# Moving operands stored by even and odd tokens, with another order of state loads and another beginning, in a two-layer decoder step

**Profiler page.** The page is one execution under the profiler, slowest core; times in us unless marked ns, Lnnn a source line. Parts: engine busy times, 40 slices in busy tenths (PEclk is TensorE's granted clock), DMA queues, the critical chain, the costliest instruction groups (busy, mean ns, idle before and its releaser), DMA issues.

```text
span 1498.6 us, 28596 instructions
## 1 busy us (share of the span) xinstructions
PE 1471.1 (98%) x11806; PEld 1400.8 (93%) x11806; DVE 841.6 (56%) x969; ACT 659.2 (44%) x675; POOL 144.5 (10%) x269
## 2 busy tenths in 40 slices
PE   8999999999999999999999999999998999999998
PEld 7999999999677999999999999999986789999998
DVE  6555445456456665555465554554664566655543
ACT  5444346434236454443454444463341554544432
POOL 1000000242232000000000000003432300000000
PEclk9999999999999999999999999999999999999999
DMA  8555454687697455554555544547868935555452
GB/s 289 168 168 164 155 171 157 221 275 237 220 330 247 142 168 169 168 162 157 159 168 168 168 161 155 181 151 247 270 202 284 310 132 169 169 162 159 154 174 85
DMA packets 240928, 284.66 MB, mean 190 GB/s; under 512 B 8096, under 2 KB 223456, under 8 KB 240832
## 3 DMA queue, kind: packets, MB, share of 16 engines
q1 hardware_dynamic: 219136, 212.48, 44.4%
q0 software_dynamic: 21216, 69.49, 13.9%
q10 hardware_dynamic: 480, 1.34, 0.2%
HBM read 275.02 MB, written 8.26 MB: 189 GB/s over the span
## 4 chain that ended last, share of the span: by engine, by line
PE 88%; DMA 4%; ACT 3%; DVE 2%; issue 2%; POOLq 1%; POOL 0%; SPq 0%; ACTq 0%; DVEq 0%
PE ps L780 26%; PE ps L782 25%; PE ps L781 25%; PE ps L945 3%; DMA attn_s<-in_state_ret 2%; PE ps L1032 2%; PE ps L955 2%; ACT w_hi L518 1%; DVE w_lo L1330 1%; DMA kv<-in_cache_k 1%; POOLq L458 1%; PE ps L931 1%; DMA gain_rows<-in_g_ffn 0%; DMA kv<-in_cache_v 0%; PE ps L1133 0%
## 5 line engine op out<-in xcount | busy, mean ns | idle before, releaser
L780 PE MATMUL ps<-h_hi,w_hi 128*128 128x288 f32 x2112 | 638.3, 302 | 1.6 <-DVE w_lo L1330 0.8
L781 PE MATMUL ps<-h_hi,w_lo 128*128 128x288 f32 x2112 | 623.9, 295 | 0.0
L782 PE MATMUL ps<-h_lo,w_hi 128*128 128x288 f32 x2112 | 622.3, 295 | 0.0
L1330 DVE TENSOR_TENSOR w_lo<-raw,w_hi 128x2048 fp32r<-128x2048 f32 (+1 forms) x195 | 438.2, 2247 | 265.8 <-ACT w_hi L518 265.8
L518 ACT ACTIVATE w_hi<-raw 128x2048 fp32r<-128x2048 f32 (+1 forms) x195 | 366.4, 1879 | 399.6 <-PE ps L782 399.5
L780 PEld LDWEIGHTS ps<-h_hi,w_hi 128*128 128x128 f32 x2112 | 397.1, 188 | 22.7 <-issue 20.6
L781 PEld LDWEIGHTS ps<-h_hi,w_lo 128*128 128x128 f32 x2112 | 398.1, 189 | 0.6
L782 PEld LDWEIGHTS ps<-h_lo,w_hi 128*128 128x128 f32 x2112 | 398.5, 189 | 0.0
L782 PE MATMUL ps<-arena,w_hi 128*128 128x288 f32 x704 | 208.6, 296 | 0.0
L780 PE MATMUL ps<-arena,w_hi 128*128 128x288 f32 x704 | 208.3, 296 | 0.0
L781 PE MATMUL ps<-arena,w_lo 128*128 128x288 f32 x704 | 205.5, 292 | 0.0
(11 more groups left out here) (217 smaller groups left out, 1318.8 us busy)
## 6 DMA issues: line engine op xcount, KB each, us to landing
raw<-in_w_ffn SPq DMA_DIRECT2D x103, 1024.0 KB, 5.3
raw<-in_w_in SPq DMA_DIRECT2D x44, 1024.0 KB, 6.8
kv<-in_cache_k POOLq DMA_DIRECT2D x128, 256.0 KB, 3.8
kv<-in_cache_v POOLq DMA_DIRECT2D x128, 256.0 KB, 4.9
raw<-in_w_ffn SPq DMA_DIRECT2D x32, 896.0 KB, 4.9
raw<-in_w_o SPq DMA_DIRECT2D x8, 1024.0 KB, 5.2
attn_s<-in_state_ret SPq DMA_DIRECT2D x8, 512.0 KB, 10.1
out<-attn_s SPq DMA_DIRECT2D x8, 512.0 KB, 7.7
```

Source lines behind the costliest of these rows:

```text
L780: pe.matmul(out, w, x, start=start, stop=False)
L781: pe.matmul(out, wl, x, start=False, stop=False)
L782: return pe.matmul(out, w, xl, start=False, stop=stop)
L1330: dve.tensor_tensor(w_lo[:, at, 0:n], raw[:, at, 0:n], w_hi[:, k % 2, 0:n].bitcast(F32), ALU.subtract)\
```

**Timings so far.**

- median of 3 runs: 1501.31 us (1499.09 to 1503.3)
- profiled execution: 1500.42 us, span 1498.6 us
- TensorE busy: 1471.1 us, 11806 matmuls
- VectorE, ScalarE, GpSimd busy: 841.6, 659.2, 144.5 us
- granted TensorE clock, mean: 0.993 of 2.4 GHz
- HBM read, written: 275.02 MB, 8.26 MB

**Computes.**

```python
def swiglu(x, w1, w3, w2):
    return (jax.nn.silu(x @ w1) * (x @ w3)) @ w2

# per layer, D_MODEL = 1024, D_FF = 2816
x = x + 0.5 * swiglu(rmsnorm(x, g_ffn1), w1_ffn1, w3_ffn1, w2_ffn1)
h = rmsnorm(x, g_mix)
z = h @ w_in                     # 1024 x 5632
...                              # q and k norms
oa = attend(qa, ka, va)          # block-sparse attention, 8 heads x 64; the sample group reads 8 x 8 cache pages
o_r, s_new = retain(qr, kr, vr)  # retention, 4 heads x 128 x 128; the sample group has a state for each of 8 sequences
...                              # group norm, gate
merged = jax.nn.sigmoid(gate_a) * (oa @ w_pa) + jax.nn.sigmoid(gate_r) * (o_r @ w_pr)
x = x + merged @ w_o
x = x + 0.5 * swiglu(rmsnorm(x, g_ffn2), w1_ffn2, w3_ffn2, w2_ffn2)
```

**Patch.** The moving operands of all weight products are stored with the even tokens in the first half of a row of 288 and the odd tokens in the second (`halves`, `turns`), and `triple` reads the two halves in turns, so the matmul sees the tokens in their old order. The copies and subtractions that write these operands have strided inputs for it. State 0 has a place of its own, and loads and stores of the states have another order; projection slab 0 is split earlier on ScalarE. At the beginning the sample rows are padded with zeroes to full tiles, the first gain has its own tile, and the first weight split comes ahead of the first scaled copy. At the end the last block of 256 columns is two of 128, and 24 matmuls whose result nobody reads, with moving operands in eight patterns, are added after the last transposes.

```diff
+def halves(x):
+    return x.rearrange("p c (a b) -> p c a b", a=2)
+
+def turns(x):
+    return x.rearrange("p c (b a) -> p c a b", a=2)
...
-                        last = act.activation(h_hi[:, c, :], xT[:, c, :], ACT.Copy, scale=gain(of, g0 + c))
+                        last = act.activation(halves(h_hi[:, c:c + 1, :]), turns(xT[:, c:c + 1, :]), ACT.Copy, scale=gain(of, g0 + c))
...
-                    act.activation(hid_hi[:, ds(i * 2, 2), :], hid_f[:, buf], ACT.Copy).then_inc(hid_hi_done.sem, 1)
+                    act.activation(halves(hid_hi[:, ds(i * 2, 2), :]), turns(hid_f[:, buf]), ACT.Copy).then_inc(hid_hi_done.sem, 1)
...
-                    dve.tensor_tensor(hid_lo[:, at, :], hid_f[:, buf], hid_hi[:, at, :].bitcast(F32), ALU.subtract).then_inc(hid_done.sem, 1)
+                    dve.tensor_tensor(halves(hid_lo[:, at, :]), turns(hid_f[:, buf]), halves(hid_hi[:, at, :].bitcast(F32)), ALU.subtract).then_inc(hid_done.sem, 1)
...
+            def in_turns(x):
+                return x.rearrange("p (a b) -> p b a", a=2)
+
             def triple(out, w, wl, x, xl, start, stop):
 
+                x, xl = in_turns(x), in_turns(xl)
                 pe.matmul(out, w, x, start=start, stop=False)
                 pe.matmul(out, wl, x, start=False, stop=False)
                 return pe.matmul(out, w, xl, start=False, stop=stop)
...
-        state = attn_s[:, 0:2048].rearrange("p (a b e) -> p a b e", a=2, b=8)
+        states = [attn_s[:, at:at + 1024].rearrange("p (b e) -> p b e", b=8) for at in (0, 1024)]
+        first_state = z[:, ZGA + 4:ZN, :].rearrange("p c t -> p (c t)")[:, 0:1024].rearrange("p (b e) -> p b e", b=8)
+        state = (first_state, states[0], states[1], states[0])
...
-                for m in range(18):
+                for m in range(17):
                     z_slab(m)
-
+                load_state(0)
+                z_slab(17)
+                sp.wait_ge(sm_tr.sem, sm_tr.after(layer, 2))
+                load_state(1)
+                z_slab(18)
+                load_state(2)
+                store_state(0)
+                z_slab(19)
+                store_state(1)
+                sp.wait_ge(state_stored[1].sem, state_stored[1].after(layer, 1))
+                load_state(3)
...
-                    rows = P if t < 2 else TS
-                    last = pe.transpose(ps[:, c, t * P:t * P + rows], stage[0:rows, t, c * P:(c + 1) * P], ident[0:rows, 0:rows])
+                    last = pe.transpose(ps[:, c, t * P:(t + 1) * P], stage[:, t, c * P:(c + 1) * P], ident)
...
+Y_COLS = ((0, 256), (256, 512), (512, 768), (768, 896), (896, 1024))
...
             rows_out(DP - 1)
+            rows_out(DP)
+
+            def unread(moving):
+                for n in range(3):
+                    pe.matmul(ps[:, 4 + n % 2, 0:T], w_hi[:, 0, 0:P], moving, start=True, stop=True, skip_group_check=True)
+
+            row = w_hi[:, 0, 512:512 + T]
+            for run in (2, 4, 8, 16, 48):
+                unread(row.rearrange("p (a b r) -> p b a r", a=2, r=run))
+            unread(row.rearrange("p (a b) -> p b a", a=4))
+            unread(row.rearrange("p (a b) -> p b a", a=18))
+            unread(w_hi[:, 0, 512:832].rearrange("p (a b) -> p a b", a=2)[:, :, 0:T // 2])
```

More of the change, by code:

```diff
@@ L220, in trunk @@
         stage = over("stage", [P, 3, D_MODEL], F32, 0)
+        first_rows = over("first_rows", [P, P], F32, 24 * chunk)
         y_rows = kv[:, :, :, :].rearrange("p s j n -> p (s j n)")[:, 0:3 * D_MODEL].rearrange("p (t d) -> p t d", t=3)
@@ L289, in trunk @@
         kv_stored = signal("kv_stored", 4, 0, 16)
-        state_loaded = [signal(f"state_loaded{s}", 2, 0, 16) for s in range(2)]
-        state_stored = [signal(f"state_stored{s}", 2, 0, 16) for s in range(2)]
+        state_loaded = [signal(f"state_loaded{h}", 1, 0, 16) for h in range(H_R)]
+        state_stored = [signal(f"state_stored{h}", 1, 0, 16) for h in range(H_R)]
         state_p_stored = signal("state_p_stored", 1, 0, 16)
@@ L333, in trunk @@
         first_tr, gains_done, zeroed = signal("first_tr"), signal("gains_done"), signal("zeroed")
+        rows_zeroed, gain_zeroed, first_gain_tr = signal("rows_zeroed"), signal("gain_zeroed"), signal("first_gain_tr")
+        last_half = signal("last_half")
         y_tr, y_act, y_dve, y_stored = signal("y_tr"), signal("y_act"), signal("y_dve"), signal("y_stored", 1, 0, 16)
@@ L344, in trunk @@
         v_pages = cache_v.rearrange("l n p h d -> (l n) p (h d)")
+        n_first = C_AT["ones"][0] + C_AT["ones"][1]
         block = ctx.enter_context(nc.Block())
@@ L373, in up_slabs @@
                             load(layer, 0, first + s, up[f][s], (0, KC), 0)
-                    sp.wait_ge(gains_loaded.sem, 16 * 8)
+                    sp.wait_ge(gains_loaded.sem, 16 * 9)
                     with sp.Fori(0, UP_PAIRS // 2) as t:
@@ L384, in _ @@
                 up_slabs(0, UP1)
+                if layer == 0:
+                    sp.dma_start(const[:, n_first:], consts[:, n_first:]).then_inc(consts_loaded.sem, 16)
                 down_slabs(0, DOWN1)
@@ L398, in load_state @@
                     src = state_ret[ds(layer, 1), :, h, :, :].rearrange("l b d e -> d (l b) e")
-                    sp.dma_start(state[:, h % 2], src).then_inc(state_loaded[h % 2].sem, 16)
+                    sp.dma_start(state[h], src).then_inc(state_loaded[h].sem, 16)
                 def store_state(h):
@@ L403, in store_state @@
                     sp.dma_start(state_sample[ds(layer, 1), :, h, :, :].rearrange("l b d e -> d (l b) e"),
[L404 to L409, removed]
-                for m in range(18):
-                    z_slab(m)
+                                 state[h]).then_inc(state_stored[h].sem, 16)
+                for m in range(17):
+                    z_slab(m)
+                load_state(0)
[9 more added lines that the diff above has]
+                load_state(3)
+                z_slab(20)
+                store_state(2)
+                z_slab(21)
                 sp.wait_ge(state_p_read.sem, state_p_read.after(layer, 1))
@@ L435, in _ @@
                 down_slabs(1, DOWN2)
-            for i in range(DP):
-                cols = slice(i * CW, (i + 1) * CW)
+            for i, (a, b) in enumerate(Y_COLS):
                 sp.wait_ge(y_act.sem, i + 1)
-                sp.dma_start(y_prompt[0, :, cols].rearrange("(t p) d -> p t d", p=P), y_rows[:, 0:2, cols]).then_inc(y_stored.sem, 16)
+                sp.dma_start(y_prompt[0, :, a:b].rearrange("(t p) d -> p t d", p=P), y_rows[:, 0:2, a:b]).then_inc(y_stored.sem, 16)
                 sp.wait_ge(y_dve.sem, i + 1)
[L441 to L444, removed]
+                sp.dma_start(y_sample.rearrange("b s d -> (b s) d")[:, a:b], y_rows[0:TS, 2, a:b]).then_inc(y_stored.sem, 16)
+            sp.wait_ge(y_stored.sem, 16 * 2 * len(Y_COLS))
+            for h in range(H_R):
+                sp.wait_ge(state_stored[h].sem, state_stored[h].after(DEPTH, 0))
             sp.wait_ge(state_p_stored.sem, 16 * DEPTH)
@@ L449, in _ @@
         def _(pool):
+            pool.memset(first_rows[:, :], 0.0).then_inc(gain_zeroed.sem, 1)
             pool.dma_start(pages[:, :], page_table.rearrange("(o b) n -> o (b n)", o=1)).then_inc(pages_loaded.sem, 16)
             pool.wait_ge(pages_loaded.sem, 16)
-            pool.wait_ge(gains_loaded.sem, 16 * 8)
+            pool.wait_ge(gains_loaded.sem, 16 * 9)
             for layer in range(DEPTH):
@@ L492, in _ @@
         def _(act):
[L494 to L497, removed]
+            act.dma_start(const[:, 0:n_first], consts[:, 0:n_first]).then_inc(x_loaded.sem, 16)
+            act.wait_ge(gain_zeroed.sem, 1)
+            act.dma_start(first_rows[0:DEPTH * KC, :], g_ffn1.rearrange("l (c p) -> (l c) p", p=P)).then_inc(first_gain.sem, 16)
+            act.dma_start(stage[0:TS, 2, :], x_sample.rearrange("b s d -> (b s) d")).then_inc(x_loaded.sem, 16)
             for (row, n), arr in zip(G_PARTS, (g_ffn1, g_mix, g_ffn2, gn_gain, gn_bias)):
                 act.dma_start(gain_rows[DEPTH * row:DEPTH * (row + n), :], arr.rearrange("l (c p) -> (l c) p", p=P))\
-                    .then_inc((gains_loaded if row else first_gain).sem, 16)
+                    .then_inc(gains_loaded.sem, 16)
             for (row, n), arr in zip(G_PARTS[5:], (g_q, g_k)):
@@ L503, in _ @@
                     act.dma_start(gain_rows[DEPTH * row:DEPTH * (row + 1), half * D_A:(half + 1) * D_A], arr).then_inc(gains_loaded.sem, 16)
-            act.dma_start(const[:, n_first:], consts[:, n_first:]).then_inc(consts_loaded.sem, 16)
+            act.wait_ge(zeroed.sem, 2)
+            act.activation(mx[:, 0:1], small[:, 0, 0:1], ACT.Copy)
             def rows_out(i):
                 act.wait_ge(y_tr.sem, i + 1)
-                act.activation(y_rows[:, 0:2, i * CW:(i + 1) * CW], ps[:, 2 * (i % 2), :].rearrange("p (t d) -> p t d", t=2), ACT.Copy).then_inc(y_act.sem, 1)
+                a, b = Y_COLS[i]
```

(84 more changed lines are left out.)

12 lines of the change are left out of this document (removed).

**Forecast.** TensorE, busy for 98% of the span, sets the end. From 1501 us: 92 off for the read, 5 back for DMA waits, 5 off for states, 2 off for start and last block, 2 added: 1409, said 1410 (1378 to 1502).

**After the run.** Run time went down by 7.1%.

The changed kernel takes 1394.17 us (median of 4 runs, 1392.51 to 1398.17) against 1500.2 us in the same session, a ratio of 0.9295 (95% interval 0.9269 to 0.9321): 106 us less. The 1500.2 us are the median of four runs of the kernel before, one more than in its own table. The profiled execution has a span of 1390.8 us and a mean granted clock of 1.000 (0.993 before).

The account below looks back on a forecast made before the run.

Parts of the forecast that it names:

- The main cause: the read of the moving operand: Weight-helper products: a four-byte moving read falls short of the array; the new read saves 10 ns each, 92 us.
- The reason for it: Moving read of the weight products: addresses of following columns 576 bytes apart spread the reads so that they keep up.
- What is given back: Two slices with cache pages, DMA at eight and nine tenths: about 5 us of the gain comes back as waits.
- The small terms: States, start, split last block and unread products: 5, 2 us off, 2 us added; alone they leave about 1,495 us.
- the states' wait: Retention product: state 0's own room and earlier loads remove most of its 5.9 us wait, summed as 5 us.
- The start and the end: Start and split last block give some 2 us; the 24 unread products at the end cost 1 to 2 us.
- a read that gets slower: Rival, weight products: the read gains from neighbours, so 133 ns grows by 30 ns, about 1,770 us; slower 0.23.

**Why the prediction was right, and where it was not.**

The forecast was 1410 us (1378 to 1502); the time came out at 1394.17 us.

**The main cause: the read of the moving operand, right.** The kernel got faster mainly because each of its 9,216 weight products of 288 columns takes TensorE 122.5 ns instead of 132.8 at the full clock, once its moving operand is read in turns from two halves. I had taken the 13 ns above the 120 that 288 columns take at 2.4 GHz for a read that falls behind the array, and had forecast 10 ns back; 10.3 came. With the read in turns put alone into the kernel before, it took 1418.36 us, ratio 0.9452: 82 of the 106 us.

**The reason for it, only half right.** I had said that reads 576 bytes apart spread better. The distance is not the reason: with columns read in turns from places 16 bytes apart the kernel took 1418.06 us, the same. In unread products at the end, every alternation from 16 to 6144 bytes apart took 122.5 ns, neighbours 131 ns, alternation 8 bytes apart 131 ns, and the 16-byte one begun 8 bytes off 132 ns; every second word took 254 ns. These times fit an engine that fetches columns with two readers in turns, each of which loses time when its next word lies in another group of 16 bytes. Neighbours give each reader two words a group, alternation over 16 bytes gives it four. The two readers are inferred from the times; nothing in the trace names them. And the count of words is not the whole price. Among the 24 unread products of the changed kernel, runs of two words taken alternately from two places took 185 ns and words from four places 288 bytes apart 153 ns, though by the same count each reader has one word a visit, as in the 254 ns. Runs of four words taken alternately, two words a visit, took 136 to 147 ns and not 131. What sets those prices stays open; the kernel's own read doesn't hang on it.

At the lower of the two clocks the same neighbours take 240 ns, just 288 columns at 1.2 GHz: there the fetch adds nothing.

The Trainium skill's page "SBUF — State Buffer", section "Door 1: The DMA port swizzle", says that accesses within one 16-byte line run at full rate if there are at least two of them, that each step to a new line is paid for, and that fp32 may be strided by up to four elements for free. The 16 bytes agree with the patterns here. But neighbours, four words a line or two for each supposed reader, took 131 ns against 122.5, and a stride of two, which still hits each line twice, took 254 ns; so for the moving operand the measurement decides against the free stride.

The Trainium skill's page "TensorE: Matmul & The Clock Gate", section "Wait — 56ns, not 53.3ns?", gives columns / 2.4 GHz plus about 2.5 ns for back-to-back matmuls. The trace agrees for reads in turns of 288 and 512 columns (122.5 and 216 ns), is 3 ns above it for 256 in turns (112 ns), and does not agree for neighbours of four bytes (131 and 230 ns for 288 and 512).

**What is given back: too small, and in the wrong place.** 10.3 ns times 9,216 are 95 us; the kernel got 82. I had set 5 us for longer waits on the DMA of cache pages. (The row of DMA shares before has eight or nine tenths in five slices behind the first, not in two.) That step failed: between the changed kernel with reading and storing put back to natural order and the changed kernel itself, TensorE's waits for cached keys grew from 0.2 to 2.1 us, but those for cached values fell from 3.1 to 0.7. What grew were waits for the other engines: for the weight remainder from 0.8 to 3.1 us, for ScalarE's squares in the norm of q and k from 0.2 to 1.8, for VectorE's copies of cached keys from 2.0 to 2.8, and some smaller ones. All waits of TensorE together went from 10.2 to 16.3 us, 6 of the 13 us. That these are chains of other engines whose length didn't shrink with the products is a reading of the rows and was not tested. The other 7 us were not taken apart.

**The small terms, mis-sized.** I had given the states, the beginning, the last block and the unread products 5 us together; with the read put back to natural order the kernel took 1476.27 us, ratio 0.9835, 24 us less. Two steps failed. First, I priced the states' wait at its own 5.9 us and overlooked the clock behind it: after each of the four waits of 2.35 to 3.51 us (in each of the two layers one for the first state load and one for the first projection slab) TensorE ran for some microseconds at half its clock, 1.2 GHz. A mean clock of 0.993 over 1498.6 us means, as an estimate, 10.5 us lost, and the changed kernel has 1.000. With only the states' places and order changed the kernel took 1488.88 us, 9.8 us less by the ratio. Second, I left out the earlier split of the first projection slab entirely, although 6.2 us of waits without a named releaser stood in the same view of waits: ScalarE split that slab only after copies that themselves waited for TensorE. That part alone gave 11.6 us (1488.15 us). The start and the end came out small, as forecast: with the read put back, the first weight product starts 1.7 us sooner (13.87 us instead of 15.58), and from the start of the last one to the end of the span it is 5.5 us before and 5.4 us after, so the split last block and the 24 unread products about cancel. The three parts add up to 23 of the 24 us.

That the sum came within 16 us is partly luck, for the two errors had opposite signs: 5 us too much from the read, net of what is given back, and 19 us too little from the rest. The read and the rest add up: 82 + 24 = 106 us. I had given 0.23 to a read that gets slower, 163 ns a product and 1770 us. That didn't happen, as this alternation leaves each supposed reader a run of neighbouring words; with runs of two words it took 185 ns, so a slower read lay close by in the choice of pattern.

**What to carry to other kernels.**

Compare the distance between two matmul starts with columns over the granted clock; a remainder that stays with no waits can be a fetch that lags, and a few products with another order of reading, added at the end, show whether it is. For four-byte moving operands, try reading in turns from two halves of a row, or from places 16 bytes apart that begin on 16 bytes, and store the operand so that the order comes out right. And price an idle stretch of TensorE with the clock behind it: look at the granted clock of the next ten microseconds before calling a wait of 2 us small.

**What the runs showed of the hardware that was not expected.**

- Moving operands of four bytes: 122.5 ns for 288 columns when alternate columns stay four words in a 16-byte group, 131 for two, 254 for every second word (one). 512 columns: 216 and 230 ns.
- The distance didn't matter between 16 and 6144 bytes. The alignment did at 16 bytes apart: begun 8 bytes off it took 132 ns. With two long rows it did not: 584 bytes apart, where the second row begins 8 bytes off, took 122.5 ns.
- One word per group isn't one price. Alternate runs of two words took 185 ns for 288 columns, words from four places 288 bytes apart 153 ns, from eighteen places 64 bytes apart 245 ns (starts of the unread products of the changed kernel). Why these differ stays open.
- Each of the four waits of 2.35 to 3.51 us inside the kernel before was followed by a stretch at half clock; together they are 11.4 us of waits and, by the mean clock, an estimated 10.5 us of lost clock. A wait of 1.58 us in the kernel with all but the read changed was followed by none.
